# SSD mixer of an encoder trunk: the preparation for all chunks moves into the chunk loop's own buffers, and two products change engines

## The edit

The preparation's barrier goes. Its buffers become views of buffers of the chunk loop: `da3` in `seg`, `rem` in the first half of `Y`, the constants in the second half of `Y`, `dif` and `tot` in `state`, the sums in PSUM banks of `pintra`, `pin` and `pX`. PE's running sums are announced by quarters of four chunks, and DVE splits them quarter by quarter (`cum_parts`), with short instructions of 512 columns; the two casts on rows 32 to 63 and 64 to 95 no longer wait for each other. PE waits for the first quarter before the first `decays`, for the fourth before the first product into `pX`. The skip matrices are made by POOL, after `xdt` of chunk 0 and before `xdt` of chunk 1; DVE waits for them before its loop, PE before iteration 1. `xdd` is made by ACT in place of POOL, by 16 instructions of 64 columns (one per head, the decay as the scale), after the four exponentials of the same chunk and before L1719. The first two loads of `z` no longer wait for the preparation.

```diff
-    mp = C.mark()
-    (buffers and bodies of sp_prep, dve_prep, pe_prep, act_prep; C.release(mp))
...
+    da3 = seg[:, :, :, :].rearrange("p a b i -> p (a b i)").rearrange("p (c x) -> p c x", x=96)
+    rem = Y2[0:96, 0, :].rearrange("p (a i) -> p a i", a=2)
+    tri, onesf, sel, Dt = Y2[:, 1, 0:128], Y2[:, 1, 128:256], Y2[0:96, 1, 256:272], Y2[:, 1, 272:320].rearrange("p (i h) -> p i h", h=16)
+    dif = state[:, 0:256].rearrange("p (c h) -> p c h", h=16)
+    tot = state[:, 256:512].rearrange("p (c h) -> p c h", h=16)
+    psm = pout[:, 0, :].rearrange("p (i c h) -> p i c h", i=2, h=16)
+    pcum = [pout[0:96, 1, :], pin[0][0:96, :], pin[1][0:96, :], pX[0:96, :]]
...
     def pe():
+        t_.matmul(psm[:, 0, :, :], tri, da)
+        t_.matmul(psm[:, 1, :, :], onesf, da).then_inc(*sum_mm.inc())
+        for q in range(4):
+            for i in range(4):
+                ins = t_.matmul(pcum[q][:, i * 128:(i + 1) * 128], da3[:, 4 * q + i, :], tri)
+            ins.then_inc(*cum_mm.inc())
+        t_.wait_ge(*P_made.at(0))
         for it in range(NT + 2):
+            if it == 1:
+                t_.wait_ge(*P_made.at(2))
+                t_.wait_ge(*exped.at(2))
+                t_.wait_ge(*di_made.at(1))
...
                 if c > 0:
                     t_.wait_ge(*st_step.at(2 * (c - 1) + 1))
+                else:
+                    t_.wait_ge(*P_made.at(3))
...
     def act():
...
+                s.wait_ge(*xdt_made.at(c))
+                if c > 0:
+                    s.wait_ge(*st_mm.at(c - 1))
+                for h in range(16):
+                    ins = s.activation(xdd[:, h * 64:(h + 1) * 64], xdt[c % 2][:, h * 64:(h + 1) * 64], AF.Copy,
+                                       scale=dtda[:, c, 16 + h:17 + h])
+                ins.then_inc(*xdd_made.inc())
...
+    def cum_parts(q):
+        Pq = P[:, 4 * q:4 * q + 4, :].rearrange("p c i -> p (c i)")
+        r_ = rem[:, q % 2, :]
+        v.wait_ge(*cum_mm.at(q))
+        serial(v, dstep, v.tensor_copy(Pq, pcum[q]))
+        serial(v, dstep, v.tensor_tensor(r_, pcum[q], Pq, ALU.subtract))
+        v.tensor_copy(Pq[32:64, :], r_[32:64, :]).then_inc(*dstep.inc())
+        serial(v, dstep, v.tensor_copy(Pq[64:96, :], r_[64:96, :]))
+        serial(v, dstep, v.tensor_tensor(r_[64:96, :], r_[64:96, :], Pq[64:96, :], ALU.subtract))
+        v.tensor_copy(Pq[64:96, :], r_[64:96, :]).then_inc(*P_made.inc())
...
     def dve():
...
+        v.tensor_tensor(Dt[:, 2, :], Dt[:, 0, :], Dt[:, 1, :], ALU.subtract).then_inc(*di_ready.inc())
...
+        for q in range(4):
+            cum_parts(q)
...
         v.memset(state_bf[1][:], 0.0).then_inc(*begun.inc())
+        v.wait_ge(*di_made.at(1))
...
     def pool():
         for c in range(NT):
             i2 = c % 2
+            if c == 1:
+                g.wait_ge(*di_ready.at(0))
+                for i in range(2):
+                    g.tensor_tensor(DI[:, i, :, :], C.identf[:, :].unsqueeze(1).to_broadcast([128, 16, 128]),
+                                    Dt[:, 1 + i, :].unsqueeze(2).to_broadcast([128, 16, 128]), ALU.mult).then_inc(*di_made.inc())
             if c >= 2:
                 g.wait_ge(*y_mm.at(c - 2))
                 g.wait_ge(*xdd_made.at(c - 2))
             g.tensor_tensor(h16(xdt[i2][:, :]), h16(xs[:, c, :]),
                             dtda[:, c, 0:16].unsqueeze(2).to_broadcast([128, 16, 64]), ALU.mult).then_inc(*xdt_made.inc())
-            g.wait_ge(*xdt_made.at(c))
-            if c > 0:
-                g.wait_ge(*st_mm.at(c - 1))
-            g.tensor_tensor(h16(xdd[:, :]), h16(xdt[i2][:, :]),
-                            dtda[:, c, 16:32].unsqueeze(2).to_broadcast([128, 16, 64]), ALU.mult).then_inc(*xdd_made.inc())
```

More of the change, by code:

```diff
@@ L1524, in ssd_stage @@
[L1524 to L1592, removed]
     state = C.sbuf("state", [128, 512], F32)
@@ L1598, in ssd_stage @@
     z_c = C.sbufs("sz", NS, [128, 1024], BF16)
-    seg = C.sbufs("seg", 3, [128, 4, 128], F32)
+    seg = C.sbuf("seg", [128, 3, 4, 128], F32)
     sc = C.sbufs("scT", 2, [128, 16, 128], BF16)
@@ L1602, in ssd_stage @@
     xdd = C.sbuf("xdd", [128, 1024], BF16)
-    Y = C.sbufs("Y", 2, [128, 1024], F32)
+    Y2 = C.sbuf("Y", [128, 2, 1024], F32)
+    Y = [Y2[:, i, :] for i in range(2)]
     Yn = C.sbuf("Yn", [128, 1024], BF16)
@@ L1622, in sp @@
     def sp():
+        nc.sync.dma_start(out=tri, in_=I["c_tri"]).then_inc(*const_in.inc())
+        nc.sync.dma_start(out=sel, in_=I["c_sel"]).then_inc(*const_in.inc())
+        nc.sync.dma_start(out=Dt[:, 0, :], in_=I["ssd_d"][0].partition_broadcast(128)).then_inc(*const_in.inc())
+        nc.sync.dma_start(out=ng[:], in_=I["ssd_norm_g"][0].partition_broadcast(128)).then_inc(*const_in.inc())
         for c in range(NT):
@@ L1648, in inside @@
                 t_.matmul(po, DI[:, 1, h, :], xs[:, c, cols], start=False, stop=True)
+        t_.wait_ge(*set_.at(3))
+        t_.wait_ge(*const_in.at(3))
+        da = dtda[:, :, 16:32]
+        t_.matmul(psm[:, 0, :, :], tri, da)
[5 more added lines that the diff above has]
+        t_.wait_ge(*P_made.at(0))
         for it in range(NT + 2):
+            if it == 1:
+                t_.wait_ge(*P_made.at(2))
+                t_.wait_ge(*exped.at(2))
+                t_.wait_ge(*di_made.at(1))
             c = it - 1
@@ L1704, in act @@
     def act():
+        s.wait_ge(*sums_ready)
+        s.activation(ecum[:], psm[:, 0, :, :], AF.Exp).then_inc(*exped.inc())
+        s.activation(dte, dif, AF.Exp).then_inc(*exped.inc())
+        s.activation(tot, tot, AF.Exp).then_inc(*exped.inc())
+        s.wait_ge(*exped.at(1))
         for it in range(NT + 2):
@@ L1735, in act @@
                 s.activation(ss[c % 2][:, 1:2], ss[c % 2][:, 1:2], AF.Exp, scale=-0.5).then_inc(*y_root.inc())
-    def dve():
+    def cum_parts(q):
[8 more added lines that the diff above has]
+        v.tensor_copy(Pq[64:96, :], r_[64:96, :]).then_inc(*P_made.inc())
+    def dve():
+        v.memset(onesf, 1.0).then_inc(*set_.inc())
+        serial(v, dstep, v.memset(da3, 0.0))
+        for i in range(3):
+            v.tensor_copy(da3[:, :, 32 * i:32 * i + 16], dtda[:, :, 16:32]).then_inc(*set_.inc())
+        v.wait_ge(*const_in.at(3))
+        v.tensor_copy(S[:], sel.unsqueeze(2).to_broadcast([96, 16, 128])).then_inc(*dstep.inc())
+        v.tensor_scalar(nsel[:], sel, -1.0, None, ALU.mult).then_inc(*dstep.inc())
+        v.tensor_scalar(mneg[:], tri, -1.0, 1e30, ALU.add, ALU.mult).then_inc(*dstep.inc())
+        serial(v, dstep, v.tensor_copy(Db[:], Dt[:, 0, :]))
+        serial(v, dstep, v.tensor_copy(Dt[:, 1, :], Db[:]))
+        v.tensor_tensor(Dt[:, 2, :], Dt[:, 0, :], Dt[:, 1, :], ALU.subtract).then_inc(*di_ready.inc())
+        v.wait_ge(*sum_mm.at(0))
+        serial(v, dstep, v.tensor_copy(tot, psm[:, 1, :, :]))
+        serial(v, dstep, v.tensor_tensor(dif, tot, psm[:, 0, :, :], ALU.subtract))
+        steps["sums"] = dstep.now()
+        for q in range(4):
+            cum_parts(q)
+        v.wait_ge(*exped.at(2))
+        for r in range(2):
+            rows = slice(64 * r, 64 * r + 64)
+            ins = v.tensor_copy(decP[rows, :, :, :], tot[rows, :, :].rearrange("p c (q r e) -> p c q r e", q=2, r=2)[:, :, :, r, :])
+            ins.then_inc(*dstep.inc())
+        v.wait_ge(*dstep.now())
         v.memset(state[:], 0.0).then_inc(*begun.inc())
         v.memset(state_bf[1][:], 0.0).then_inc(*begun.inc())
+        v.wait_ge(*di_made.at(1))
         for it in range(NT + 2):
@@ L1782, in dve @@
                 v.wait_ge(*y_step.at(4 * c + 1))
[L1783 removed]
+                v.tensor_tensor(Y_, pout[:, :, :].rearrange("p q i -> p (q i)"), Y_, ALU.add).then_inc(*y_step.inc())
                 v.wait_ge(*y_step.at(4 * c + 2))
                 v.wait_ge(*z_in[c % NS].at(c // NS))
[L1786 removed]
+                v.tensor_tensor(Y_, Y_, z_c[c % NS][:], ALU.mult).then_inc(*y_step.inc())
     def pool():
@@ L1795, in pool @@
                             dtda[:, c, 0:16].unsqueeze(2).to_broadcast([128, 16, 64]), ALU.mult).then_inc(*xdt_made.inc())
-            g.wait_ge(*xdt_made.at(c))
-            if c > 0:
-                g.wait_ge(*st_mm.at(c - 1))
-            g.tensor_tensor(h16(xdd[:, :]), h16(xdt[i2][:, :]),
-                            dtda[:, c, 16:32].unsqueeze(2).to_broadcast([128, 16, 64]), ALU.mult).then_inc(*xdd_made.inc())
+    steps = {}
+    dve()
+    sums_ready = steps["sums"]
     sp()
@@ L1804, in ssd_stage @@
     act()
-    dve()
     pool()
```

23 lines of the change are left out of this document (8 added, 15 removed).

## The program it belongs to

```python
xdt = x * dt[..., None]
a_cum = cumsum(da)                                   # per head, inside a chunk
seg = exp(where(causal, a_cum[l] - a_cum[s], -inf))
y = ((C @ B^T) * seg) @ xdt
decay_to_end = exp(a_cum[-1] - a_cum)
states = einsum(B, decay_to_end, xdt)
carry = carry * exp(a_cum[-1]) + states              # chunk after chunk
y = y + (C @ previous carry) * exp(a_cum) + d_skip * x
y = rmsnorm(y * silu(z), norm_g)
```

## The kernel as it stood

| | |
|---|---|
| time before | 2638.93 us, median of 3 runs (2635.82 to 2639.48) |
| profiled execution | 2655.99 us; span of its slowest core (core 2) 2654.5 us |
| spans of the eight cores | 2616.0 to 2654.5 us |
| preparation | 499.1 to 530.8 us of the span |
| chunk loop | 530.8 to 753.7 us |
| busy over the span | PE 79%, DVE 40%, ACT 32%, POOL 18% |

### One profiled run, no edit

How to read it: one execution, slowest core, us unless ns; L and a number is a source line. 1 busy time by engine, 2 the same in 40 slices (tenths; PEclk the granted TensorE clock), 3 DMA queues, 4 the chain that set the end, 5 groups by cost and what they waited for, 6 DMA issues and landing times.

```text
span 2654.5 us, 33596 instructions; the slowest of 8 cores (2616.0 to 2654.5 us)
## 1 busy us (share of the span) xinstructions
PE 2085.1 (79%) x11151; PEld 1027.8 (39%) x11151; DVE 1059.4 (40%) x1784; ACT 854.7 (32%) x1693; POOL 482.9 (18%) x450
## 2 busy tenths in 40 slices
PE   3258639566669999999999985935445999999997
PEld 2123215344434444444444432413332444444443
DVE  6417648667734211131130343428570332222112
ACT  3416429533322210131143311517561121122112
POOL 0000015332200221221100134013231012112200
PEclk8578769777779999999999997967677999999987
DMA  5144340300030786887845525575746148779844
GB/s 152 18 80 87 81 72 2 57 25 19 21 58 1 72 80 65 83 74 73 98 119 123 108 65 91 88 163 155 198 123 145 38 49 79 71 73 142 83 45 96
DMA packets 469910, 217.15 MB, mean 82 GB/s; under 512 B 377408, under 2 KB 451168, under 8 KB 469616
## 3 DMA queue, kind: packets, MB, share of 16 engines
q0 software_dynamic: 320864, 96.03, 35.2%
q1 hardware_dynamic: 148880, 118.98, 15.6%
HBM read 254.10 MB, written 56.87 MB: 117 GB/s over the span
## 4 chain that ended last, share of the span: by engine, by line
PE 60%; DMA 6%; DVE 5%; issue 3%; SPq 3%; ACT 3%; POOLq 1%; POOL 1%; DVEq 0%; ACTq 0%; PEldq 0%
PE gps L406 12%; PE ups L416 12%; PE dps L437 10%; PE pv L1899 8%; PE po L692 7%; DMA Gc<-d_G 2%; PE pq L2192 1%; PE pA L2028 1%; DMA wd<-ffn_down_w 1%; POOLq L174 1%; PE pk L2197 1%; SPq L2327 1%; PE pB L2028 1%; DVE Y L1778 1%; SPq L2326 1%
## 5 line engine op out<-in xcount | busy, mean ns | idle before, releaser
L406 PE MATMUL gps<-hnT,wg 128*128 128x512 bf16 x1408 | 335.7, 382 | 4.8 <-DVEq L174 2.4
L416 PE MATMUL ups<-hnT,wu 128*128 128x512 bf16 x1408 | 334.2, 380 | 0.0
L437 PE MATMUL dps<-aT,wd 128*128 128x512 bf16 x1408 | 328.6, 393 | 3.1 <-DMA wd<-ffn_down_w 1.7
L554 DVE TENSOR_TENSOR aT<-ups,sg 128x512 bf16<-128x512 f32 x176 | 121.7, 691 | 471.2 <-PE ups L416 437.7
L499 ACT ACTIVATE sg<-gps 128x512 f32<-128x512 f32 x176 | 105.0, 597 | 543.1 <-PE gps L406 543.1
L1899 PE MATMUL pv<-wv,hnT 128*128 128x512 bf16 x1024 | 223.1, 381 | 6.7 <-POOLq L174 6.7
L437 PEld LDWEIGHTS dps<-aT,wd 128*128 128x128 bf16 x1408 | 141.0, 100 | 176.4 <-issue 56.2
L406 PEld LDWEIGHTS gps<-hnT,wg 128*128 128x128 bf16 x1408 | 138.3, 98 | 173.3 <-issue 12.2
L289 POOL DMA_DIRECT2D wg<-ffn_gate_w x88 | 77.5, 880 | 698.6 <-PE ups L416 659.4
L416 PEld LDWEIGHTS ups<-hnT,wu 128*128 128x128 bf16 x1408 | 138.1, 98 | 167.3 <-issue 5.4
L1899 PEld LDWEIGHTS pv<-wv,hnT 128*128 128x128 bf16 x1024 | 100.6, 98 | 129.1 <-issue 9.7
(11 more groups left out here) (363 smaller groups left out, 3312.8 us busy)
## 6 DMA issues: line engine op xcount, KB each, us to landing
wg<-ffn_gate_w POOLq DMA_DIRECT2D x88, 256.0 KB, 4.6
wu<-ffn_up_w POOLq DMA_DIRECT2D x88, 256.0 KB, 5.6
wd<-ffn_down_w POOLq DMA_DIRECT2D x32, 704.0 KB, 8.6
xt<-x SPq DMA_DIRECT2D x16, 512.0 KB, 5.0
wv<-od_in_w POOLq DMA_DIRECT2D x8, 1024.0 KB, 10.8
d_V<-vs SPq DMA_DIRECT2D x64, 128.0 KB, 1.8
d_G<-vs SPq DMA_DIRECT2D x64, 128.0 KB, 1.8
Vc<-d_V SPq DMA_DIRECT2D x16, 512.0 KB, 5.3
```

Source lines behind the costliest of these rows:

```text
L406: ins = t_.matmul(gps[n % 2][:], wg[w % 3][:, k, :], hnT[:, k, t0:t0 + 512], start=(k == 0), stop=(k == KT - 1))
L416: ins = t_.matmul(ups[n % 2][:], wu[w % 3][:, k, :], hnT[:, k, t0:t0 + 512], start=(k == 0), stop=(k == KT - 1))
L437: ins = t_.matmul(dps[n % 2][:], wd[w % 2][:, f, :], aT[:, f, blk * 512:(blk + 1) * 512], start=(f == 0), stop=(f == FT - 1))
L554: v.tensor_tensor(aT[:, ft, blk * 512:(blk + 1) * 512], ups[n % 2][:], sg[n % 2][:], ALU.mult).then_inc(*acted.inc())
```

## A guess before measuring

The kernel was taken to be bound by a chunk-loop cycle of DVE, L1786 waiting for POOL, then PE at half clock. Loop -30, first iteration +2.9, end +0.3, preparation +3.1 sum to -23.7 us: 2615, range 2596 to 2641.

## Timing with the edit

The kernel now needs 0.52% less time.

The changed kernel takes 2625.26 us (median of 5 runs, against 2638.93 before): ratio 0.9948, 95% interval 0.9932 to 0.9963, so 13.7 us or 0.5% faster. In some executions of every kernel here, one of these five among them (2759.43 us), the cores of one die or of both run at a lower clock, and all ratios leave those out. The forecast was 2615 in a range of 2596 to 2641.

What follows compares the result with a forecast made beforehand.

Steps and rivals of the forecast that it cites:

- L1786 waits for POOL: In the chunk loop, DVE's product with `z` waits for POOL's `xdd`; freed, it takes 1.22 us, not 2.33.
- Sixteen copies at 0.23 us, 3.7 in all: In the chunk loop, ACT's sixteen `xdd` instructions follow each other every 0.23 us and take 3.7 us.
- TensorE waits for ACT until A+2.6, L1668 at A+5.6 to 5.9: Loop, A being L1778's start: state product waits for `xdd` until A+2.60; L1668 at A+5.62 or A+5.84, before A+6.73.
- The clock, the middle of two ends, 2.1 us an iteration: PE's granted clock in the loop: period shorter by 0.89 us if it always falls, 3.37 if never; 2.1 taken.
- rival 1: In the loop, PE's clock falls in every gap: -6 us in all, 2633; chance 0.20.
- The upper end of the gain: In the loop, PE's clock never falls: next L1778 at about 10.2 us, 3.37 less, -47 over 14 periods.
- The first iteration, +2.9: `xdd` of chunk 0 is ready later, delaying the first state product and PE's chain behind it: +2.9 us.
- The preparation, +3.1 with contention: Before the loop, DVE's split waits for POOL's skip-matrix products: +3.1 us, bounds -4.5 (nothing waits) and +3.1.
- the third: ACT's sixteen copies take 5.6 us and set the loop's cycle: +21 us, 2660; chance 0.12.
- The loop term: 14 periods of the chunk loop with `xdd` on ACT and a mixed clock: -30 us, between -12.5 and -47.

Runs made afterwards that it cites:

- e5: The kernel before, with POOL's `xdd` begun only after the norm of chunk c-2: ratio 0.9910 to the kernel before, 24 us less.
- e4: The changed kernel with 8 filler matmuls per iteration ahead of TensorE's wait for `xdd`: ratio 0.9826 to the kernel before, 46 us less.
- e1: The kernel before with only `xdd` moved to ACT in 16 instructions, the preparation unchanged: ratio 0.9934 to the kernel before, 17 us less.
- e2: The changed kernel with `xdd` back on POOL, so the new preparation alone: ratio 1.0005 to the kernel before.
- e9: The changed kernel with two `decays` put ahead of TensorE's wait for `xdd`: ratio 0.9925 to the kernel before.
- e6: The kernel before with 14 filler matmuls per iteration ahead of the state product: ratio 0.9958 to the kernel before, 11 us less.

## Afterwards

### Why the prediction was right, and where it was off

The sum was -24 us and the measured difference -13.7. By its steps:

- **L1786 waits for POOL**: right, for every chunk (2.0 to 2.6 us in 14 of 16 before, 1.22 or 1.23 in all 16 after, on every core), and shown by e5, which moves POOL's instruction and nothing else.
- **Sixteen copies at 0.23 us, 3.7 in all**: 0.24 and 3.9. Right.
- **TensorE waits for ACT until A+2.6, L1668 at A+5.6 to 5.9**: mis-sized. The start A-1.36 was read from an iteration at 1.2 GHz. Behind a slow iteration the copies start at A-1.20 and TensorE is released at A+3.0, behind a fast one at A-0.88 and A+3.3. The `decays` behind it ran at 1.2 GHz in both iterations of the pair, so L1668 came at A+6.2 and A+6.5. Put the measured release into the prediction's own terms (3.3 + 3.24 = 6.5) and the lower-clock period is 6.5 + 6.84 = 13.3, which is what the trace has; I had 12.7.
- **The clock, the middle of two ends, 2.1 us an iteration**: mis-sized; measured 19.1 / 14 = 1.37. In part this is the error above. But the middle was also a choice between two equally near rows and not a working, and part of the hit is luck: the clock fell in or behind 111 of 112 gaps, which is the condition of rival 1, and 2625 lies nearer to its 2633 than to 2615. What rival 1 lacked is that the clock comes back early in every second iteration. I had not foreseen the alternation. The gaps differ (3.2 us behind a fast iteration, 2.6 behind a slow one), but e5 alternates with gaps that are alike, so what makes the clock come back early stays open. The upper end of the gain was real: with the gap filled the period is 10.0 (e4), against the 10.2 worked out, and the clock is worth another 28 us in the loop of the change (168.5 - 140.8) and 26 in that of e5 (167.1 - 141.0).
- **The first iteration, +2.9**: e1 has +3.1. Right.
- **The preparation, +3.1 with contention**: the first state product is 4.5 us later in the change and 3.1 in e1, so +1.4; e2, with one product of POOL more, has +2.9. DVE waited 5.0 us, not 7.6: POOL's two products took 3.7 us each, not 5.1. I had priced them by two full f32 operands; the row of POOL's `xdd`, 3.8 us for 2,048 columns, was the right one. Casts and subtraction did wait, but it was the second cast that waited for the second product, and the subtraction for POOL's `xdt` of chunk 1 behind it (2.1 us), which isn't in my sum. Two slips are in it too: two products of 5.1 from 513.25 end at 523.45 and not at 524.2, and four quarters of 3.7 are 14.8 and not 14.6; with both put right the term is some +2.5.

The loop term, -30 against -19.1, is the whole error; the other terms together were 6.3 against some 5. Of the rivals, the third (ACT sets the cycle) has in it what ate much of the gain, at a smaller price: TensorE did wait for ACT, until A+3.0 to A+3.3 and not A+4.4, with copies 0.24 us apart and not 0.35.

What stays open: what makes the clock come back early, and why a pair of iterations takes 23.8 to 23.9 us in the change, in e5 and in e9 alike, though the single periods differ; no run varies that alone.

### What to carry to other kernels

Read the duration of an instruction against its own shortest occurrence: 2.33 us against 1.22 named the contention before anything was run, and moving POOL's instruction past DVE's last one with two SBUF operands was at least as good as moving it to another engine: 24 us against 17 with intervals that overlap, and 20.6 against 15.1 in the stage, because ACT's copies also lengthen the first iteration by 3.5. Where the granted clock changes within a loop's iteration, it is a term of the sum as large as the rest: work out the gap after a fast iteration and after a slow one, don't take the middle of two neighbouring rows for a forecast of the clock, and try filler matmuls in the gap as a cheap test of what the clock is worth. Place them so that they delay nothing that another engine waits for: in e6 they moved POOL's instruction onto the next one of DVE with two SBUF operands. An engine that takes over work puts it into its own queue; look up where in the fastest iteration, and not in the average one, that queue releases the next engine.

### What the runs showed of the hardware

- A DVE cast with one SBUF operand (32x512, f32 to bf16) took 3.71 us beside POOL's products and 0.42 without them; DVE's product with two SBUF operands took 2.33 and 1.22.
- DVE's products with one operand in PSUM ran beside POOL's `xdt` (core 5, 621.1 to 623.0 us) as fast as elsewhere: two of 512 columns in 1.28 us.
- In the changed loop the granted clock fell to 0.50 in or just behind gaps of 3.2 and of 2.6 us, and in one of 3.2 us it stayed at 1.00. With 8 matmuls in the gap (1.9 us) and 1.5 us idle behind them it stayed at 1.00, but for one iteration on each of two cores.
- POOL's product of two broadcast f32 operands took 3.7 us for 2,048 columns (1.8 ns a column), that of two plain f32 operands 2.5 ns a column.
